# S5 chunk processing split into two halves of 64 chunks, with the recurrence and the output stage split alike

**Trace summary.** How to read it: one execution, slowest core, us unless ns; L and a number is a source line. 1 busy time by engine, 2 the same in 40 slices (tenths; PEclk the granted TensorE clock), 3 DMA queues, 4 the chain that set the end, 5 groups by cost and what they waited for, 6 DMA issues and landing times.

```text
span 2891.1 us, 30757 instructions; the slowest of 8 cores (2855.4 to 2891.1 us)
## 1 busy us (share of the span) xinstructions
PE 1515.9 (52%) x10480; PEld 1008.2 (35%) x10480; DVE 966.3 (33%) x2326; ACT 553.5 (19%) x889; POOL 116.4 (4%) x133
## 2 busy tenths in 40 slices
PE   0156416690012981002789422448998989989500
PEld 0123316470011870001448212334544444458400
DVE  0485463066657003664000344323221112112222
ACT  0100022620132235111532333003111111100001
POOL 1011000000000000000000000000000000000000
PEclk9965557795555995555579655558999999989755
DMA  5199134250012300000055000236544453458454
GB/s 59 14 145 145 22 117 60 37 67 0 0 58 88 46 5 4 1 0 8 1 73 67 1 0 0 97 107 95 67 59 54 56 66 51 59 90 143 125 157 151
DMA packets 247711, 173.10 MB, mean 60 GB/s; under 512 B 34994, under 2 KB 241506, under 8 KB 241506
## 3 DMA queue, kind: packets, MB, share of 16 engines
q0 software_dynamic: 185984, 92.43, 25.9%
q1 hardware_dynamic: 61572, 78.70, 8.8%
HBM read 235.05 MB, written 28.48 MB: 91 GB/s over the span
## 4 chain that ended last, share of the span: by engine, by line
PE 42%; DVE 22%; DMA 18%; issue 9%; ACT 7%; DVEq 1%; SPq 1%; ACTq 0%; POOLq 0%
PE ps L1116 7%; PE ps L654 6%; PE ps L1121 5%; PE ps L1094 4%; PE ps L1179 4%; DMA sb_wslot<-w_ada 3%; PE ps L710 2%; PE ps L745 2%; DVE sb_Hrun L697 2%; DVE sb_rec_ta L693 2%; DVE sb_rec_ta L696 2%; PE ps L840 2%; DMA sb_fya<-y_main 2%; DVE sb_rec_tb L695 2%; DVE sb_rec_tb L694 2%
## 5 line engine op out<-in xcount | busy, mean ns | idle before, releaser
L1116 PE MATMUL ps<-sb_hT,sb_wslot 128*128 128x512 bf16 (+1 forms) x1536 | 267.7, 328 | 0.0
L654 PE MATMUL ps<-sb_wslot,sb_hT 128*128 128x256 bf16 (+1 forms) x1536 | 173.3, 276 | 9.8 <-DVE sb_hT L634 9.8
L1116 PEld LDWEIGHTS ps<-sb_hT,sb_wslot 128*128 128x128 bf16 x1536 | 131.3, 99 | 125.3 <-issue 8.0
L654 PEld LDWEIGHTS ps<-sb_wslot,sb_hT 128*128 128x128 bf16 (+1 forms) x1536 | 167.8, 132 | 13.5 <-issue 10.3
L1179 PE MATMUL ps<-sb_wslot,sb_mg 128*128 128x256 bf16 x1152 | 129.9, 276 | 0.0
L616 PE MATMUL ps<-sb_identb,sb_xn 128*128 128x128 bf16 x272 | 31.7, 309 | 178.3 <-DVE sb_xn L608 178.3
L1094 PE MATMUL ps<-sb_hT,sb_wslot 128*128 128x512 bf16 (+1 forms) x768 | 125.0, 326 | 0.0
L997 PE MATMUL ps<-sb_identf,sb_Hso 128*32 128x128 f32 x32 | 5.3, 346 | 220.5 <-DVE sb_Hso L986 220.5
L1125 ACT ACTIVATE sb_sg<-ps 128x512 f32<-128x512 f32 (+1 forms) x96 | 47.1, 490 | 383.1 <-PE ps L1116 318.3
L1179 PEld LDWEIGHTS ps<-sb_wslot,sb_mg 128*128 128x128 bf16 x1152 | 113.5, 99 | 17.2 <-issue 3.0
L745 PE MATMUL ps<-sb_wslot,sb_hT 128*128 128x256 bf16 x1088 | 119.1, 273 | 0.0
(11 more groups left out here) (292 smaller groups left out, 2349.8 us busy)
## 6 DMA issues: line engine op xcount, KB each, us to landing
sb_wslot<-w_in POOLq DMA_DIRECT2D x46, 1024.0 KB, 10.4
sb_wslot<-w_ada POOLq DMA_DIRECT2D x24, 1024.0 KB, 18.0
sb_xs<-xpre SPq DMA_DIRECT2D x8, 1024.0 KB, 4.8
sb_xs<-xmain SPq DMA_DIRECT2D x8, 1024.0 KB, 4.8
sb_S0h<-gla_in SPq DMA_DIRECT2D x8, 1024.0 KB, 5.6
gla_s<-sb_Snew SPq DMA_DIRECT2D x32, 256.0 KB, 2.1
sb_wslot<-w_out POOLq DMA_DIRECT2D x8, 1024.0 KB, 14.5
y_main<-sb_oring SPq DMA_DIRECT2D x64, 128.0 KB, 3.1
```

Source lines behind the costliest of these rows:

```text
L654: k.op("pe", lambda e, kt=kt, s=s, si=si, toff=toff, C=C, ws=ws, pt=pt: e.matmul(pt[0:C, si * WC:(si + 1) * WC], lhsT=hT[:, kt, toff + s:t ...
L1116: k.op("pe", lambda e, kt=kt, pg=pg, wg=wg, mt=mt, n0=n0, nn=nn: e.matmul(pg[:, 0:nn], lhsT=wg[:, kt, mt * 128:(mt + 1) * 128], rhs=hT[:, ...
```

**Starting point.**

- time before, median of 2 runs: 2877.2 us
- profiled execution: its own time: 2892.5 us
- profiled execution: span of its slowest core: 2891.1 us
- PE busy / PEld busy: 1515.9 us (52%) / 1008.2 us (35%)
- DVE busy: 966.3 us (33%)
- ACT busy: 553.5 us (19%)
- chain that ended last: PE 42%, DVE 22%, DMA 18%, issue 9%, ACT 7%

**Task.**

```python
ab = exp(lambda * dt)                     # complex, per group and state
x[l] = cf * (u[l] @ b)                    # input of each token, per group
h[l] = ab * h[l-1] + x[l]                 # recurrence over the tokens
y[l] = Re(h[l] @ c) + d_skip * u[l]
out  = gelu(y) * sigmoid(gelu(y) @ w_glu + b_glu)
```

**Patch.** The S5 front is called for chunks 0 to 63 and again for chunks 64 to 127 (in the main pass with the 16 sample chunks), each call with its own pass over the four weight blocks of `w_in`, which are listed twice. The recurrence is called for the same halves, and the output stage becomes `s5_back`, called for half 0 between the two recurrences and for half 1 and the samples at the end. The loading of the samples' states is emitted ahead of the front. The final states of the samples are computed in two groups of eight with the same operations. `Uc`, `rec_ta`, `rec_tb` and `Yc` are allocated once for a pass; the inner barriers go.

```diff
@@ -267,8 +267,9 @@
         for blk in range(24):
             wspec(w_ada, blk * WC, WC, KT)
         for full in (False, True):
-            for i in range(4):
-                wspec(w_in, i * WC, WC, KT)
+            for rep_ in range(2):
+                for i in range(4):
+                    wspec(w_in, i * WC, WC, KT)
...
-        def s5_front(full, U2, BU2, VH, BV):
-            ntile = 9 if full else 8
+        def s5_front(ctiles, ntile, U2, BU2, VH, BVc, Uc, BUc):
             hall = hTb[0:ntile]
-            ctiles = [(0, 128, 0)] + ([(TP, NSEQ, 128)] if full else [])
-            with ExitStack() as es4:
-                k.es = es4
-                Uc = sb("Uc", [128, 16, 8, 16], BF16); BUc = Buf("Uc")
+            if True:
                 for cb in range(4):
                     ws, wb = w_next((w_in, cb * WC))
-                    for (toff, C, coff) in ctiles:
+                    for (toff, C, coff, ci) in ctiles:
...
-                barrier([BUc])
-            CT = 128 + (NSEQ if full else 0)
-            for gp in range(32):
-                pt, pb = bank()
-                for gh in range(2):
-                    g = gh * 32 + gp
-                    for ri in range(2):
-                        k.op("pe", lambda e, g=g, gh=gh, ri=ri, pt=pt: e.matmul(
-                            pt[gh * 64:(gh + 1) * 64, ri * 256:ri * 256 + CT], lhsT=Mw[:, g, ri, :], rhs=U2[:, g, 0:CT],
-                            start=True, stop=True), reads=[Bs5, BU2[g // 8]], writes=[pb])
-                k.op("act", lambda e, gp=gp, pt=pt: e.activation(
-                    out=VH[:, 1:1 + CT, :, gp].rearrange("p c r -> p r c"),
-                    in_=pt[:, :].rearrange("p (r c) -> p r c", r=2)[:, :, 0:CT], func=AF.Copy), reads=[pb], writes=[BV])
-
-        def s5_recur(VH, BV, BHh, hist):
-            with ExitStack() as es4:
-                k.es = es4
-                ta = sb("rec_ta", [128, 2, 32], F32); tb = sb("rec_tb", [128, 2, 32], F32); Br = Buf("rec")
+                                func=AF.Copy), reads=[pb], writes=[BU2[ci][g0 // 8]])
+            for (toff, C, coff, ci) in ctiles:
+                for gp in range(32):
+                    pt, pb = bank()
+                    for gh in range(2):
+                        g = gh * 32 + gp
+                        for ri in range(2):
+                            k.op("pe", lambda e, g=g, gh=gh, ri=ri, pt=pt, C=C, coff=coff: e.matmul(
+                                pt[gh * 64:(gh + 1) * 64, ri * 256:ri * 256 + C], lhsT=Mw[:, g, ri, :], rhs=U2[:, g, coff:coff + C],
+                                start=True, stop=True), reads=[Bs5, BU2[ci][g // 8]], writes=[pb])
+                    k.op("act", lambda e, gp=gp, pt=pt, C=C, coff=coff: e.activation(
+                        out=VH[:, 1 + coff:1 + coff + C, :, gp].rearrange("p c r -> p r c"),
+                        in_=pt[:, :].rearrange("p (r c) -> p r c", r=2)[:, :, 0:C], func=AF.Copy), reads=[pb], writes=[BVc[ci]])
+
+        def s5_recur(VH, BVh, BHh, hist, c0, c1, last, ta, tb, Br):
+            if True:
                 arb = ARR[:].unsqueeze(1).to_broadcast([128, 2, 32])
-                for c in range(128):
...
-                    k.op("dve", lambda e, c=c: e.tensor_tensor(out=Hrun[:], in0=ta[:], in1=VH[:, 1 + c, :, :], op=ALU.add), reads=[Br, BV], writes=[BH])
-                    if hist and c < 127:
+                    k.op("dve", lambda e, c=c: e.tensor_tensor(out=Hrun[:], in0=ta[:], in1=VH[:, 1 + c, :, :], op=ALU.add), reads=[Br, BVh], writes=[BH])
+                    if hist and not (last and c == c1 - 1):
                         k.op("act", lambda e, c=c: e.activation(out=VH[:, 1 + c, :, :], in_=Hrun[:], func=AF.Copy), reads=[BH], writes=[BHh])
-                barrier([Br])
...
-                U2 = sb("U2p", [128, NG, 128], BF16); BU2 = [Buf("U2_%d" % i) for i in range(8)]
-                VH = sb("VHp", [128, 129, 2, 32], BF16); BV = Buf("VH"); BHh = Buf("Hh")
-                s5_front(False, U2, BU2, VH, BV)
-                k.es = esP
+                U2 = sb("U2p", [128, NG, 128], BF16); BU2 = [[Buf("U2_%d_%d" % (c_, i)) for i in range(8)] for c_ in range(2)]
+                VH = sb("VHp", [128, 129, 2, 32], BF16); BVc = [Buf("VH0"), Buf("VH1")]; BHh = Buf("Hh")
+                Uc = sb("Uc", [128, 16, 8, 16], BF16); BUc = Buf("Uc")
+                ta = sb("rec_ta", [128, 2, 32], F32); tb = sb("rec_tb", [128, 2, 32], F32); Br = Buf("rec")
+                s5_front([(0, 64, 0, 0)], 8, U2, BU2, VH, BVc, Uc, BUc)
+                s5_front([(512, 64, 64, 1)], 8, U2, BU2, VH, BVc, Uc, BUc)
                 gla_proj(glp, False)
-                s5_recur(VH, BV, BHh, False)
+                s5_recur(VH, BVc[0], BHh, False, 0, 64, False, ta, tb, Br)
+                s5_recur(VH, BVc[1], BHh, False, 64, 128, True, ta, tb, Br)
...
-            U2 = sb("U2m", [128, NG, 128 + NSEQ], BF16); BU2 = [Buf("U2m_%d" % i) for i in range(8)]
-            VH = sb("VHm", [128, 129 + NSEQ, 2, 32], BF16); BV = Buf("VHm"); BHh = Buf("Hhm")
+            U2 = sb("U2m", [128, NG, 128 + NSEQ], BF16); BU2 = [[Buf("U2m_%d_%d" % (c_, i)) for i in range(8)] for c_ in range(3)]
+            VH = sb("VHm", [128, 129 + NSEQ, 2, 32], BF16); BVc = [Buf("VHm%d" % c_) for c_ in range(3)]; BHh = [Buf("Hhm0"), Buf("Hhm1")]
             Hsin = sb("Hsin", [128, NSEQ, 2, 32], F32); BHs = Buf("Hsin")
             Hsb = sb("Hsb", [128, NSEQ, 2, 32], BF16)
-            s5_front(True, U2, BU2, VH, BV)
-            k.es = esM
+            Uc = sb("Uc", [128, 16, 8, 16], BF16); BUc = Buf("Uc")
+            ta = sb("rec_ta", [128, 2, 32], F32); tb = sb("rec_tb", [128, 2, 32], F32); Br = Buf("rec")
+            Yc = [sb("Yc%d" % i, [64, 8, 128], BF16) for i in range(2)]; BYc = [Buf("Yc%d" % i) for i in range(2)]
...
-            k.op("act", lambda e: e.activation(out=VH[:, 0, :, :], in_=Hrun[:], func=AF.Copy), reads=[BH], writes=[BHh])
-            s5_recur(VH, BV, BHh, True)
-            with ExitStack() as es5:
-                k.es = es5
...
-            k.es = esM
-            with ExitStack() as es5:
-                k.es = es5
-                Yc = [sb("Yc%d" % i, [128, 8, 128], BF16) for i in range(2)]; BYc = [Buf("Yc%d" % i) for i in range(2)]
-                Ycs = [sb("Ycs%d" % i, [NSEQ, 8, 128], BF16) for i in range(2)]; BYcs = [Buf("Ycs%d" % i) for i in range(2)]
+            k.op("act", lambda e: e.activation(out=VH[:, 0, :, :], in_=Hrun[:], func=AF.Copy), reads=[BH], writes=[BHh[0]])
+            CT_H0 = (0, 64, 0, 0); CT_H1 = (512, 64, 64, 1); CT_S = (TP, NSEQ, 128, 2)
+            s5_front([CT_H0], 9, U2, BU2, VH, BVc, Uc, BUc)
+            s5_front([CT_H1, CT_S], 9, U2, BU2, VH, BVc, Uc, BUc)
+
+            def s5_back(ctl):
                 for ct in range(8):
-                    for ci, (toff, C, coff) in enumerate(((0, 128, 0), (TP, NSEQ, 128))):
-                        yc, byc = (Yc[ct % 2], BYc[ct % 2]) if ci == 0 else (Ycs[ct % 2], BYcs[ct % 2])
+                    for (toff, C, coff, ci) in ctl:
+                        yc, byc = Yc[ct % 2], BYc[ct % 2]
...
                                 for ri, YY in enumerate((Ybr, Ybn)):
-                                    hp = VH[rows, 0:128, ri, gp] if ci == 0 else Hsb[rows, :, ri, gp]
+                                    hp = VH[rows, coff:coff + C, ri, gp] if ci < 2 else Hsb[rows, :, ri, gp]
                                     k.op("pe", lambda e, out=out, hp=hp, YY=YY, rows=rows, gp=gp, ri=ri: e.matmul(out, lhsT=hp, rhs=YY[rows, gp, 1:9, :], start=False, stop=(ri == 1)),
-                                         reads=[BHh, BHs, Bs5], writes=[pb])
+                                         reads=BHh + [BHs, Bs5], writes=[pb])
...
-                barrier(BYc + BYcs)
+
+            s5_recur(VH, BVc[0], BHh[0], True, 0, 64, False, ta, tb, Br)
+            s5_back([CT_H0])
+            s5_recur(VH, BVc[1], BHh[1], True, 64, 128, True, ta, tb, Br)
+            BV = BVc[2]
+            with ExitStack() as es5:
+                k.es = es5
+                HQ = 8
+                Hso = sb("Hso", [128, HQ, 2, 32], F32); BHo = Buf("Hso")
+                t16b = sb("t16b", [128, HQ, 2, 32], F32); Bt16 = Buf("t16")
...
+                outs_wait.extend(BSo)
+                barrier([BHo, Bt16] + BSo)
+            k.es = esM
+            s5_back([CT_H1, CT_S])
             k.es = esM
             dump("ay", ay[:], [128, 8, TM], [Bay], BF16)
             dump("Hrun_main", Hrun[:], [128, 2, 32], [BH])
-            barrier([BV, BHh, BHs, Bdump] + BU2 + [Bs5] + psb)
+            barrier(BVc + BHh + [BHs, Bdump, BUc, Br] + BU2[0] + BU2[1] + BU2[2] + BYc + [Bs5] + psb)
```

More of the change, by code:

```diff
@@ L671, in s5_front @@
                                 out=U2[:, g0:g0 + 8, coff:coff + C], in_=ptb[:, 0:1024].rearrange("p (g c) -> p g c", g=8)[:, :, 0:C],
-                                func=AF.Copy), reads=[pb], writes=[BU2[g0 // 8]])
-                barrier([BUc])
-            CT = 128 + (NSEQ if full else 0)
```

(75 more changed lines are left out.)

**Forecast.** Bounds: TensorE streaming in the front, ScalarE copies into VH, VectorE's chain of small operations in the recurrence. Main-pass additions of 137 us less 20 gained in the pre-pass make 117 us slower: 2990 us, range 2945 to 3030.

**Outcome.** New time over old: 1.0484, so slower.

The kernel takes 3020.1 us, median of 11 runs, beside 2885.96 us for the kernel before in the same comparisons. The ratio is 1.0484, 95% interval 1.0448 to 1.0520: slower by 4.8%, some 139 us of 2877. (The ratio leaves disturbed runs out, so it is not quite the quotient of the medians.) The forecast was 2990 us, 2945 to 3030.

A forecast was written before the change was run, and what follows sets the result against it.

The forecast's parts named there:

- this order: Main pass: state copies stand in ScalarE's order behind the earlier stage's copies and GELUs, so no overlap; all added work exposed.
- A half of the chunks costs as much streaming as the whole: Fronts: a projection matmul streams 256 weight columns for any chunk count; four more units add 64 us in each pass.
- The output stage: Main pass: a tile's two units take 13.2 us; eight more units at half that add 53 us.
- The copies into `VH`: Main pass: 96 smaller copies replace 32 that took 46 us, adding about 12 us.
- The samples' states: Main pass: their loading has less behind which to hide, adding some 8 us.
- The pre-pass: Its first half recurrence, without ScalarE copies, hides the second front; 64 + 21 us lie ahead; gain about 20 us.
- The case for not slower: Main pass: recurrences hide some 100 us of second front and 53 us of output stage: about 2840 us; within 2%, 0.07.

**Why the prediction was right, and what it mis-sized.**

The forecast was 2990 us (2945 to 3030) and slower by over 2% at 0.9; the kernel took 3020.1 us, 4.8% longer (interval 4.5 to 5.2). The mechanism was the forecast one; the sum was 20 us short.

**Main cause.** In the main pass nothing of the split overlaps, so what it adds, 148 us by the traces, lies on the path. The state copies of a recurrence stand on ScalarE behind all the copies and GELUs of the stage emitted before them, and VectorE may not rewrite the state until its copy is done. After the first step of half 0 VectorE waited 164.8 us, until the second front's copies were through, and after the first step of half 1 it waited 53.7 us for the first output stage. With the same instructions emitted alternately the kernel took 0.9965 of the time before (0.9934 to 0.9996): the reordering alone took back the whole loss. The prediction had named this order as the reason. The Trainium skill, page "TensorE: Matmul & The Clock Gate", section "Architectural detail: the array is 16× 32×32, not 1× 128×128", calls the queues of ScalarE and VectorE strict FIFO; the two waits agree.

**A half of the chunks costs as much streaming as the whole.** Right, and the largest term. A unit is the 128 projection matmuls of one weight block with one set of chunks. The prediction said 64 us for four more units in the main pass; the trace shows 71.4 + 133.2 - 128.5 = 76 us, and with the main front alone put back the kernel was 2.85 points (82 us, by the trace 77) faster. The prediction took a unit at 16.1 us, from units with 128 or 16 chunks; one with 64 has 15.56 us of matmuls instead of 14.1 and starts 17.1 us after the one before.

**The output stage.** Said: 53 us, since it works on eight tiles of channels once more. The first output stage took 56 us, but the last took 98.4 instead of 106.9, since the copy into `ay` of a half is shorter (2.45 us beside 4.71). With the output stage alone put back 1.46 points (42 us, by the trace 45) were gained. The prediction left the shorter copy out.

**The copies into `VH`.** Said: 12 us more in the main pass, for 96 smaller copies instead of 32. They hold up what follows the fronts for 20.8 + 38.8 us after, and for 49.2 before: 10 us.

**The samples' states.** Said: 8 us for loading them with less beside it. Ahead of the front they lie bare for 21.3 us, where they showed for some 3 before the recurrence: 17 to 18 us. With the loading alone put back behind the fronts the trace shows 9 us less, the time 0.4 points (11 us) with overlapping intervals; the rest of this term is not settled.

**The pre-pass.** Said: it gains 20 us, since its recurrence has no copies on ScalarE and so hides the second front. It does hide it, and gained 13 us in the trace, and 0.32% (9 us, 4 to 15) where the change was made there alone. What was missed is mainly again the unit of 64 chunks: the first front took 71.4 us, where the whole front had taken 67.1 and both were put at 64. The copies ahead of the recurrence fell from 45.0 to 26.7 us, by 18.3 and not 21.

**The case for not slower.** Its strongest form was put at 2840 us, if ScalarE's order did not hold the recurrences back. With the recurrence steps emitted alternately with the other stages it was out of the way, and the kernel came to about 2867 us: the overlap paid for the added work and hardly more. In that kernel the samples' loads still lay bare, and TensorE still waited 63.5 us for copies of half 1 that the first output stage does not use.

The terms come to 76 + 47 + 10 + 17 - 13 = 137 us, beside the 117 forecast and 133 between the two profiled spans. The forecast was short by 12 us for the streaming, 9 for the samples' states and 7 for the pre-pass, and over by 6 for the output stage and 2 for the copies. Most errors go one way, so the time came out 10 us below the top of the range.

**What to carry to other kernels.**

Before splitting a stage to overlap it, list for each engine the order in which its instructions are emitted: a small copy on an in-order engine that the other side has to wait for ties the two halves together, however free the other engines are. Splitting the stationary side of a matmul saves nothing on TensorE: a half streams as many columns as the whole (here 128 matmuls took 14.1 us with 128 chunks, 15.56 with 64 and 14.1 with 16), so the split has to hide all of that before it gains. Here the one better order that was run only won back what the doubling cost.

**What the runs showed of the hardware that was not expected.**

By the profile's records a weight load of 64 columns took longer than one of 128. Groups of weight loads in the main fronts (busy us, mean ns | idle before), after the change:

```profile
...
L651 PEld LDWEIGHTS ps<-sb_wslot,sb_hT 128*64 128x64 bf16 x1024 | 128.0, 209 | 0.9 <-issue 0.6
L651 PEld LDWEIGHTS ps<-sb_wslot,sb_hT 128*16 128x16 bf16 x512 | 54.3, 107 | 1.5
...
```

and before it:

```profile
...
L654 PEld LDWEIGHTS ps<-sb_wslot,sb_hT 128*128 128x128 bf16 x512 | 56.8, 145 | 6.0 <-issue 5.2
...
```

All three take every eighth column of `hT`. With 64 columns the record of a load lasts 209 ns, with 128 it lasts 145. Records of neighbouring loads overlap, so these are not rates: by busy time it is 128.0 / 1024 = 125 ns a load with 64 and 56.8 / 512 = 111 ns with 128. The loads with 64 go with the longer spacing of the matmuls, 15.56 / 128 = 122 ns instead of 110. The Trainium skill, page "TensorE: Matmul & The Clock Gate", section "Weight-path perf modes — Fast Weight Load (FWL) and DoubleRow", says that the fast weight load is on when the number of weights is 128 and the input type is not FP32; the order of 64 and 128 agrees with that, but no run here isolates it.
